# Input-projection units woven as halves into the attention steps of a hybrid decoder layer

### What is the reference?

```python
def rmsnorm(x, w):
    return x * lax.rsqrt(jnp.mean(x * x, axis=-1, keepdims=True) + EPS) * w

h = rmsnorm(x, norm_w) @ w_in          # 1024 -> 1536 + 512 + 8 + 3*512 + 2*1024 columns
qkv, z, b_lg, a_lg, qb, kb, vb, ga, gb = jnp.split(h, offsets, axis=-1)

# causal convolution of width 4 over tokens, then SiLU
xp = jnp.concatenate([buf, qkv], axis=1)
y = sum(xp[:, i:i + length] * w[i] for i in range(4))
qkv, new_buf = jax.nn.silu(y), xp[:, -3:]

beta = jax.nn.sigmoid(b_lg)
g = -jnp.exp(a_log) * jax.nn.softplus(a_lg + dt_bias)
# o_a: gated delta rule of q, k, v, g, beta; 4 heads of 128
on = o_a * lax.rsqrt(jnp.mean(o_a * o_a, -1, keepdims=True) + EPS) * delta_norm_w
y_a = (on * jax.nn.silu(z)) @ w_proj_a

# softmax attention, 8 heads of 64, causal (all past blocks are selected for 512 tokens)
q, k = partial_rope(qb, pos), partial_rope(kb, pos)
y_b = softmax(mask(q @ k.T * DB ** -0.5)) @ vb @ w_proj_b

mixed = jax.nn.sigmoid(ga) * y_a + jax.nn.sigmoid(gb) * y_b
h = x + mixed @ w_out
h = h + jnp.square(jax.nn.relu(rmsnorm(h, norm2_w) @ w_up)) @ w_down
```

### Which lines change?

- Units 13 to 28 are no longer done before the attention. Each is cut into two halves (four of the eight slices of the contraction each), and one half is issued in each of the 32 attention steps. They all use one PSUM slot, and are copied raw to SBUF (`mq`), from which the convolution taps, the tail and z are read.
- Gate 0 follows the 32 steps, gates 1 to 5 run before the selection of blocks, 6 and 7 stay where they were. Gates 1 and 2 are no longer spread over the attention.
- The rotations of q and k and the turned heads move into units 6 to 12 and the first two steps.
- Key groups reduced: 10 in the units 8 to 12, 36 in the attention steps, the last 18 between the gates.
- SiLU and the sigmoids are formed from tanh: ScalarE's tanh of half the argument, and VectorE's (1 + tanh) times the rest, with the factor one half in the convolution weights and in the merge.
- SyncE's queue loads the weights of units 4 to 32, in between the key pages; the loop over key pages is unrolled.

The diff, cut to its core (left out: placements in SBUF, names of semaphores, PSUM banks of the turned probabilities (now one) and of the rows, and the same tanh forms for the sampled tokens and the merge):

```diff
--- before.py
+++ after.py
@@ -56,6 +56,7 @@
 CHUNK = 128
 NCH = SEQ // CHUNK
 NORM_AT, TURN_AT, HIGH_AT, LOW_AT = 1, 2, 3, 4
+GATES_KEYS = 6
 NA = HB * SEQ // P
 ATT_SCALE = DB ** -0.5
 Q_SCALE = DA ** -0.5
@@ -71,7 +72,6 @@
 U_GATE = N1
 U_MERGE = U_GATE + 16
 U_OUT = U_MERGE + 8
-GATES_EARLY = 3
 U_MLP = U_OUT + 8
 NU = U_MLP + 64
 
@@ -110,12 +110,18 @@
 
 
 GROUPS = NS * NPAGE // 2
-U_C, U_Z, U_TURN = 13, 25, 17
+U_C, U_Z, U_TURN = 13, 25, 7
+NC12, NWOVEN = U_Z - U_C, N1 - U_C
 
 
 def keys_in_unit(u):
 
-    return 0 if u < 8 else 2 if u < U_C or u >= U_Z else 1 + u % 2
+    return 0 if u < 8 else 2
+
+
+def keys_in_step(n):
+
+    return 2 if n % 8 == 5 else 1
 
 
 R_N1, R_N2, R_CW, R_DN, R_NF, R_N = 0, 8, 16, 64, 65, 73
...
+        def woven_ps():
+
+            return unit_ps(1)
...
         def gate_ps(n):
-            return unit_ps(3 if n < GATES_EARLY else (U_GATE + n) % 2)
-
-
-        def gate_share(n):
-
-            return (GATES_EARLY - 1) * KT * (n + 1) // NA
+            return unit_ps(n % 2)
...
@@ -480,25 +489,45 @@
                 sp.dma_start(qb[:].rearrange("p b c -> p (b c)"),
                              bc(qb_dram.rearrange("(o b) c -> o (b c)", o=1), [P, NS * WB])).then_inc(qb_landed, 16)
 
-            def stream(cache, first, base, b=None):
+            def key_group(g):
+
+                if g >= 4:
+                    sp.wait_ge(S["k_red"], g - 3)
+                for i in range(2):
+                    page = sp.value_load(pt[0:1, 2 * g + i:2 * g + i + 1], min_val=0, max_val=npool - 1)
+                    sp.dma_start(ring[:, g % 4, i, :], ck[bass.ds(page, 1), :, :].rearrange("o l c -> l (o c)"))\
+                        .then_inc(kv_landed[g % 4], 16)
+
+            for g in range(4):
+                key_group(g)
+            load_unit(sp, 4)
+            load_unit(sp, 5)
+            groups = 4
+            for u in range(U_C):
+                load_unit(sp, u + 6)
+                if u == 4:
+                    keep_queries()
+                for g in range(groups, groups + keys_in_unit(u)):
+                    key_group(g)
+                groups += keys_in_unit(u)
+            for n in range(NA):
+                if n and n % 2 == 0 and U_C + 5 + n // 2 < U_GATE + 4:
+                    load_unit(sp, U_C + 5 + n // 2)
+                for g in range(groups, groups + keys_in_step(n)):
+                    key_group(g)
+                groups += keys_in_step(n)
+            for g in range(groups, GROUPS):
+                key_group(g)
+
...
-            for u, (kind, j, _) in enumerate(UNITS1):
-                if u + 5 < U_GATE + 4:
-                    load_unit(act, u + 5)
+            def head_out(n):
+                act.wait_ge(S["qk_turned"], n + 1)
+                A((qt if n < 4 else kt)[:, n % 4], bank(7), ACT.Copy, scale=ATT_SCALE if n < 4 else 1.0)\
+                    .then_inc(S["qk_out"], 1)
+
+            for u, (kind, j, _) in enumerate(UNITS1[:U_C]):
...
@@ -661,27 +688,8 @@
                         act.wait_ge(unit_out, u + 1)
                         A(vnew_s[:, j], mq[:, m % 2, SEQ:NT], ACT.Copy).then_inc(S["vn_out"], 1)
                         act.wait_ge(S["vn_out"], j + 1)
-                elif kind == "ba":
+                else:
                     A(baf[:], unit_ps(u % 2)[0:8, :], ACT.Copy).then_inc(unit_out, 1)
-                elif kind == "c":
-                    if j == 0:
-                        act.wait_ge(S["rope_k"], 2)
-                    if j >= 2:
-                        act.wait_ge(S["tm_turned"], j - 1)
-                    A(cvr[:, j % 2], unit_ps(u % 2)[:, 0:SEQ], ACT.Copy,
-                      scale=fw[:, R_CW + 36 + j:R_CW + 37 + j]).then_inc(S["tap_out"], 1)
-                    A(tail[:, j], unit_ps(u % 2)[:, SEQ - 3:NT], ACT.Copy).then_inc(unit_out, 1)
-                    if j >= 1:
-                        silu(j - 1)
-                    if j >= 2:
-                        conv_turned_out(j - 2)
...
                 if u == 4:
                     act.wait_ge(S["ht_out"], 10)
                     act.dma_start(ht_dram, ht[:]).then_inc(ht_kept, 16)
-                if u == 13:
-
-                    act.wait_ge(S["rope_k"], 2)
-                    act.dma_start(k_prompt[0, 0].rearrange("(t p) h d -> p t (h d)", p=P), mtqk[:, :, WB:])\
-                        .then_inc(stored_kv, 16)
-                    act.dma_start(k_sample[0].rearrange("b s h d -> (b s) (h d)"), mts[:, WB:2 * WB])\
-                        .then_inc(stored_kv, 16)
-                if u == 14:
-
-                    A(beta[:], ba[:, :, 0:HA], ACT.Sigmoid).then_inc(*did("sig_out"))
+                if u == 7:
+
+                    act.wait_ge(*done("ba_out"))
+                    A(beta[:], ba[:, :, 0:HA], ACT.Tanh, scale=0.5).then_inc(*did("sig_out"))
                     link(A(alog[:], alog[:], ACT.Exp))
                     act.wait_ge(*done("sp_in"))
                     link(A(gt[:], gt[:], ACT.Exp, scale=-1.0))
                     A(gt[:], gt[:], ACT.Ln, bias=1.0).then_inc(*did("sp_out"))
-                if u == 15:
+                if U_TURN <= u:
+                    head_out(u - U_TURN)
+
+
+            def unit_raw(m):
+
+                act.wait_ge(unit_done, U_C + m + 1)
+                if m < 2:
+                    act.wait_ge(S["mq_turned"], 11 + m)
+                elif m - 2 < NC12:
+                    act.wait_ge(S["conv_out"], m - 1)
+                else:
+                    act.wait_ge(*done(f"z_out{m - 2 - NC12}"))
+                A(mq[:, m % 2], woven_ps(), ACT.Copy).then_inc(unit_out, 1)
+
+            def conv_taps(m):
+
+                act.wait_ge(unit_out, U_C + m + 1)
+                if m >= 2:
+                    act.wait_ge(S["tm_turned"], m - 1)
+                A(cvr[:, m % 2], mq[:, m % 2, 0:SEQ], ACT.Copy, scale=fw[:, R_CW + 36 + m:R_CW + 37 + m])\
+                    .then_inc(S["tap_out"], 1)
+                ins = A(tail[:, m], mq[:, m % 2, SEQ - 3:NT], ACT.Copy)
+                if m == NC12 - 1:
+                    ins.then_inc(*did("tails_kept"))
+
+            def conv_tanh(m):
+                act.wait_ge(S["conv_out"], m + 1)
+                if m:
+                    act.wait_ge(S["silu_out"], m)
+                A(th[:], cvr[:, m % 2], ACT.Tanh).then_inc(S["th_out"], 1)
+
+            def z_tanh(m):
+                act.wait_ge(unit_out, U_C + m + 1)
+                A(zs[:, m - NC12], mq[:, m % 2], ACT.Tanh, scale=0.5)\
+                    .then_inc(*did(f"z_th{m - NC12}"))
+
+            def turned_probs(n):
+                act.wait_ge(S["pt_turned"], n + 1)
+                if n >= 2:
+                    act.wait_ge(S["att_pv"], n - 1)
+                M = (n // HB + 1) * P
+                A(probt[:, n % 2, 0:M], bank(4, M), ACT.Copy).then_inc(S["pt_out"], 1)
+
+            def exp_scores(n):
+                N = (n // HB + 1) * P
+                act.wait_ge(S["att_max"], n + 1)
+                if n >= 2:
+                    act.wait_ge(S["pt_turned"], n - 1)
+                A(prob[:, n % 2, 0:N], score_bank(n, N), ACT.Exp, bias=nbias[:, n % 3:n % 3 + 1],
+                  accum_out=rs[:, n:n + 1]).then_inc(S["att_exp"], 1)
+
+            def attention_high(c):
+                act.wait_ge(S["att_turned"], c + 1)
+                if c == 0:
+                    act.wait_ge(stored_kv, 64)
+                A(onb_h[:, :, c * P:(c + 1) * P], rows_bank(c).rearrange("p (t c) -> p t c", t=4),
+                  ACT.Copy).then_inc(S["onb_h_out"], 1)
+
+            turned_out(11)
+            act.wait_ge(S["rope_k"], 3)
+            act.dma_start(k_prompt[0, 0].rearrange("(t p) h d -> p t (h d)", p=P), mtqk[:, :, WB:])\
+                .then_inc(stored_kv, 16)
+            act.dma_start(k_sample[0].rearrange("b s h d -> (b s) (h d)"), mts[:, WB:2 * WB])\
+                .then_inc(stored_kv, 16)
+            act.wait_ge(ht_kept, 16)
+            exp_scores(0)
+            for n in range(NA):
+                q_t, h = divmod(n, HB)
+                m = (n - 1) // 2
+                if n % 2:
+                    unit_raw(m)
+                if n < 2:
+                    head_out(6 + n)
+                if n + 1 < NA:
+                    exp_scores(n + 1)
+                turned_probs(n)
+                if n % 2:
+                    if m < NC12:
+                        conv_taps(m)
+                    else:
+                        z_tanh(m)
+                    if 1 <= m <= NC12:
+                        conv_turned_out(m - 1)
+                    split_high(act, U_C + m + 2)
+                elif 2 <= n <= 2 * NC12:
+                    conv_tanh((n - 2) // 2)
+                if n == 1:
                     act.wait_ge(S["mt_out"], 12)
                     act.wait_ge(S["mts_out"], 12)
                     act.dma_start(v_prompt[0, 0].rearrange("(t p) h d -> p t (h d)", p=P), mtv[:])\
                         .then_inc(stored_kv, 16)
```

(220 more changed lines are left out.)

129 lines of the change are left out of this document (49 added, 80 removed).

### What does the profiler show before the change?

How to read it: one execution, slowest core, us unless ns; L and a number is a source line. 1 busy time by engine, 2 the same in 40 slices (tenths; PEclk the granted TensorE clock), 3 DMA queues, 4 the chain that set the end, 5 groups by cost and what they waited for, 6 DMA issues and landing times.

```text
span 1135.3 us, 20887 instructions
## 1 busy us (share of the span) xinstructions
PE 1054.6 (93%) x7990; PEld 967.1 (85%) x7990; DVE 570.7 (50%) x802; ACT 404.5 (36%) x641; POOL 172.0 (15%) x81
## 2 busy tenths in 40 slices
PE   5999799989987899789779999999999999999997
PEld 5999799956666678458578999999999999999997
DVE  5237998675545464454344156554434434433443
ACT  6423545333342522321241132335214314414443
POOL 0043655788510010100000000000000000000000
PEclk9999899955598899889979899999999999999999
DMA  8466876766330366765552054323333322233311
GB/s 267 126 226 185 259 204 199 231 196 193 111 94 21 93 187 177 212 168 168 184 151 63 19 169 133 109 80 107 94 94 92 92 88 87 89 91 92 92 56 75
DMA packets 179253, 152.64 MB, mean 134 GB/s; under 512 B 8913, under 2 KB 141723, under 8 KB 178918
## 3 DMA queue, kind: packets, MB, share of 16 engines
q1 hardware_dynamic: 137414, 124.73, 37.0%
q10 hardware_dynamic: 41768, 26.91, 8.2%
HBM read 142.78 MB, written 8.93 MB: 134 GB/s over the span
## 4 chain that ended last, share of the span: by engine, by line
PE 83%; DVE 8%; ACT 3%; issue 2%; DMA 1%; ACTq 1%; SPq 1%; DVEq 0%
PE ps L414 59%; PE ps L1730 7%; PE ps L1609 3%; PE ps L1718 3%; PE ps L1630 3%; PE ps L1478 2%; DVE w_low L403 2%; PE ps L1618 1%; ACT w_high L398 1%; PE ps L1837 1%; DVE lg L984 1%; ACTq L388 1%; DMA w_raw<-in_w_in 1%; PE ps L1517 1%; DVE cvr L1014 1%
## 5 line engine op out<-in xcount | busy, mean ns | idle before, releaser
L398 ACT ACTIVATE w_high<-w_raw 128x1024 fp32r<-128x1024 f32 x125 | 132.4, 1060 | 421.2 <-PE ps L414 395.5
L414 PE MATMUL ps<-xh,w_high 128*128 128x256 f32 x1216 | 258.5, 294 | 11.6 <-DVE cvr L1014 7.4
L403 DVE TENSOR_TENSOR w_low<-w_raw,w_high 128x1024 fp32r<-128x1024 f32 x125 | 165.4, 1324 | 179.2 <-ACT w_high L398 179.0
L414 PE MATMUL ps<-xl,w_high 128*128 128x256 f32 x1216 | 250.6, 288 | 0.0
L414 PE MATMUL ps<-xh,w_low 128*128 128x256 f32 x1216 | 250.4, 288 | 0.0
L414 PEld LDWEIGHTS ps<-xh,w_high 128*128 128x128 f32 x1216 | 194.5, 195 | 16.0 <-issue 15.2
L414 PEld LDWEIGHTS ps<-xl,w_high 128*128 128x128 f32 x1216 | 194.6, 194 | 0.0
L414 PEld LDWEIGHTS ps<-xh,w_low 128*128 128x128 f32 x1216 | 194.3, 194 | 0.0
L558 POOL TENSOR_TENSOR ring<-ring,qb 128x1024 f32<-128x1024 f32 x64 | 157.6, 2474 | 156.0 <-DMA ring<-in_cache_k 84.7
L414 PE MATMUL ps<-mh,w_high 128*128 128x256 f32 (+1 forms) x640 | 128.6, 282 | 2.4 <-issue 2.4
L414 PE MATMUL ps<-mh,w_low 128*128 128x256 f32 (+1 forms) x640 | 128.9, 283 | 0.0
(11 more groups left out here) (351 smaller groups left out, 1272.1 us busy)
## 6 DMA issues: line engine op xcount, KB each, us to landing
ring<-in_cache_k SPq DMA_DIRECT2D x128, 256.0 KB, 3.0
ring<-in_cache_v SPq DMA_DIRECT2D x128, 256.0 KB, 2.9
w_raw<-in_w_in ACTq DMA_DIRECT2D x74, 256.0 KB, 3.9
w_raw<-in_w_up SPq DMA_DIRECT2D x64, 256.0 KB, 3.1
w_raw<-in_w_down SPq DMA_DIRECT2D x64, 256.0 KB, 3.0
w_raw<-in_w_in SPq DMA_DIRECT2D x16, 256.0 KB, 7.6
w_raw<-in_w_out SPq DMA_DIRECT2D x16, 256.0 KB, 3.2
ht_dram<-ht ACTq DMA_DIRECT2D x1, 2080.0 KB, 14.0
```

Source lines behind the costliest of these rows:

```text
L398: act.activation(w_high[:, u % 2], w_raw[:, s], ACT.Copy).then_inc(S_hi, 1)
L403: dve.tensor_tensor(w_low[:, u % 2], w_raw[:, u % 4], w_high[:, u % 2].bitcast(F32), ALU.subtract).then_inc(S_lo, 1)
L414: last = pe.matmul(out[:, a:b], w[:, u % 2, k, :], x[:, i, a:b], start=(first + i == 0 and w is w_high and x is rhs_h), stop=(first + i == ...
```

### How fast was the old version?

| | before |
|---|---|
| median of 3 runs | 1155.55 us (1146.89 to 1157.16) |
| the profiled execution | 1137.15 us, span 1135.3 us |
| mean granted TensorE clock | 0.933 |
| busy PE / PEld / DVE / ACT / POOL | 1054.6 / 967.1 / 570.7 / 404.5 / 172.0 us |

### What was predicted before the run?

TensorE was taken to bound the stretch, at full instead of half clock, with VectorE nearly as limiting. Steps save 16 us, rotations 6, table loads 3; 16 are given back behind the attention: -9 us, 1146 us, range 1122 to 1168.

### Faster or slower?

The kernel now needs 1.8% more time.

The kernel after is slower. Over 40 runs each its median is 1157.91 us (1149.41 to 1167.93) and that of the kernel before 1147.29 us (1127.64 to 1157.16), a ratio of the medians of 1.009. The ratio over the fast runs alone, those left when executions in a slower state are set aside, is 1.0175, with a 95% interval of 1.0143 to 1.0208, so the loss is clear of the noise and its size lies between 0.9% and 2.1%. The prediction of 1146 us was a change of -9 us from the 1155.55 us of the first three runs; against the 40 runs the change is +10.6 us. The profiled executions differ by 13.1 us (1148.4 and 1135.3).

The account below looks back on a forecast made before the run.

Parts of the forecast that it names:

- TensorE runs at full clock once half a unit stands in every step: Attention steps: TensorE goes from 1.2 to 2.4 GHz; 78 us of attention, turns and waits shrink to an estimated 50.
- The way named as the strongest to the other side: Woven steps: TensorE stays at 1.2 GHz, 6 to 7 us each, about 1185 us; slower by over 1% had 0.21.
- From the first convolution unit at 150.3 us: Stretch up to the turned tails at 338.7 us: 188 us, of which 19 units take 110 and the rest 78.
- Rotations spread over earlier units save 6 us: Rotations moved into earlier units, ahead of the attention: perhaps 6 us saved.
- 1.1 us of convolution per step and 5.2 us a step: VectorE's work per woven step, 4.5 to 5 us with 1.1 of convolution; 32 steps of 5.2 and gate 0 make 172.
- The steps bring 16 us, with the rotations 22: 32 woven steps and gate 0 take 172 us in place of 188: 16 saved, and perhaps 6 more from rotations.
- Some 52 us behind the steps in place of 35.5, a cost of 16: Behind the attention: two gates moved there, 18 key groups open, selection without a gate beside it; costs 16 us.
- four groups in the ring ahead: Behind the attention: with four key groups ahead, GpSimd needs about 34 us for the open ones, just covered by gates.
- Activation table loads save 3 us: Fewer activation table loads: perhaps 3 us saved.

### Why was the prediction wrong?

The outcome: the kernel was forecast to become 9 us faster (1155.55 to 1146 us) and became 10.6 us slower (medians of 40 runs, 1147.29 and 1157.91 us). **The main cause that the runs isolate is that VectorE now waits for GpSimd.** The change copies each convolution unit from PSUM to SBUF, and VectorE's three convolution operations then read two inputs from SBUF. Their mean rose from 745 to 1678 ns (26.8 to 60.4 us for 36 of them), because each can wait for the end of a GpSimd key product of about 2.4 us. With those products cut to 16 of 1024 columns in the attention steps alone, the operations took 750 ns, the stretch from unit 13 to the turned tails fell from 196.5 to 171.4 us, and the kernel was 1% faster than the kernel before (ratio 0.9899, 0.9822 to 0.9975). With nothing left out, but each product issued as four shorter instructions, the longest convolution operation fell from 2942 to 1330 ns and the slowdown was gone (ratio 0.9991, 0.9936 to 1.0046). The second cause, of about the same weight, is the stretch behind the steps, from the turned tails to gates 6 and 7: 72.1 us in place of 35.5. Of these 36.5 us 11.6 are two gates moved there, which leaves 25. With the products cut there alone it took 62.4 us, so 10 us are GpSimd's pace on the 18 key groups left; the other 15 were not isolated.

Which steps of the prediction failed: it priced VectorE's convolution by the old duration and gave it no wait, and it put the stretch behind the steps at 52 us, where 72.1 were measured. In its own sum the first error is hidden, since the stretch that the steps replace was misread as 34 us too short; the 20 us between the forecast -9 and the measured +11 are about as much as the second error (a cost of 16 us forecast, 36.5 measured).

Point by point:

- **TensorE runs at full clock once half a unit stands in every step**: right in the main. The mean granted clock from unit 13 to the tails rose from 0.81 to 0.94, and to 0.99 where GpSimd's products were cut. The way named as the strongest to the other side, 1.2 GHz throughout the steps, did not happen; the time ended on that side all the same.
- **"From the first convolution unit at 150.3 us"**: wrong, a misread chain of waits. The piece at 150.3 us was a later unit; the first convolution unit's product began at 116.0 us (ScalarE took it out at 122.2). The stretch to be shortened was 222.7 us and not 188. A step that names a point in time should be checked with the instruction that must stand there.
- **Rotations spread over earlier units save 6 us**: open. Unit 13 began at 114.7 us after and at 116.0 us before, only 1.3 us earlier. But the last rotation ran from 115.3 to 122.1 us before, within the stretch, and the convolution units behind it held TensorE up for 7.4 us; what its move saved is inside the 27.5 us below, and no run isolates it.
- **1.1 us of convolution per step and 5.2 us a step**: the first step that failed. It took 745 ns for an operation from its form with a PSUM input, while the diff moves that input to SBUF next to a GpSimd that was busy 22.97 of 25 us in the attention of the kernel before. In the 24 steps that have convolution it cost 2.5 us and not 1.1. From the first half unit to the last product of gate 0 the kernel after took about 193 us (114.7 to 307.4), where 172 was forecast for the 32 steps and gate 0; with GpSimd's products cut in the steps it was some 167.
- **The steps bring 16 us, with the rotations 22**: the measured gain is 27.5 us, which is luck. Two errors cancelled: the stretch was 34 us longer than read, and the waits for GpSimd took back 25 us.
- **Some 52 us behind the steps in place of 35.5, a cost of 16**: the second step that failed, right in kind and far too small. It took 72.1 us, a cost of 36.5. The forecast had some 34 us for the open key groups, covered by the gates, and some 18 for the selection; measured were 49.9 us up to the selection, 16.0 of them with TensorE idle, and 22.2 us for the selection. The forecast had four groups in the ring ahead and GpSimd at work from the start. But VectorE works through its queue in order, with two weight splits, z and the last rows in front, so no key group was reduced from 303 to 313 us and no further slot came free. GpSimd then waited 8.5 us for a load and ran without a gap only from 333.2 us. With GpSimd's products behind the steps cut to 16 columns the selection started 12.2 us earlier, at 348.9 us. That the order of VectorE's work makes up the rest is read from the trace; no run isolates it.
- **Activation table loads save 3 us**: open. The eight loads of 1.28 us at the gates became one. In the kernel before two pairs of loads stand right ahead of the probabilities for which TensorE waited 4.5 and 1.9 us in the attention, and a further one is in the chain of waits ahead of the turned tails (335.5 us), so 3 us are no bad guess; what they saved is inside the 27.5 us, and no run isolates it.

The price of the convolution could have been doubted before the run. VectorE's rotation of k has two SBUF inputs as well, and the trace of the kernel before has it at 0.40 us free and at 2.40 us when it began beside a key product that ran from 114.57 us (start us, us):

```profile
108.13 0.40 DVE L994 TENSOR_TENSOR cvr<-mtqk,cf 128x256 f32<-128x256 f32 x1
115.34 2.40 DVE L994 TENSOR_TENSOR cvr<-mtqk,cf 128x256 f32<-128x256 f32 x1
```

The weight split, also with two SBUF inputs, took 1795 ns in the mean between 145 and 335 us there, and 1226 ns in the middle over the whole trace.

Added up to the first product with value pages: -27.5 + 36.5 + 2.0 (gates 6 and 7 and what follows, 16.9 to 18.8 us) = +11.0 us, of 13.1 us in the profiled executions.

### What carries over to other kernels?

Before a VectorE operation is priced by its old duration, look where both tensor inputs lie after the change: with both in SBUF and GpSimd at work it took 0.74 us when free and up to one whole GpSimd instruction more (here 2.2 us), and cutting the GpSimd instruction into four cut the longest wait to 0.6 us with no other change, at a price of 2.94 us in place of 2.39 for GpSimd's work. And when a stream of loads through a small ring is left to be drained behind a stage, look at the engine that frees the slots and at its own program order, not only at the slowest of the streaming engines: here the slots waited behind work of that engine for 10 us.

### What did the runs show of the hardware that was not expected?

- The wait lasts up to the end of the running instruction: 741 to 2942 ns for the convolution against products of 2.4 us, 740 to 1330 ns against quarters of them. GpSimd pays for the quarters: about 41 groups took 101.0 us whole and 145.0 us in quarters, of which some 22 us are the longer sum of four quarters (an estimate from 736 ns against 2.39 us) and the rest waits.
- When one VectorE operation stops colliding, another starts: with the convolution's input in PSUM, the SiLU's multiplication went from 680 to 1673 ns.
- TensorE's clock after a long wait: in the kernel after it was at 0.50 from 350 to 375 us, with TensorE busy 4.23 of 25 us, and the two gates that follow took 13.03 us where they took 11.63 us before.
